# Last keys stored before the second loads, RMS bias inside the logarithm, sliding heads one chunk later, a fourth bank, an early table use, and four output stores

### What does this kernel compute?

```python
h = rmsnorm(x, pre_attn_g)                       # D_MODEL 1024, SEQ 2048
proj = h @ w_in
qa, ka, va, qb, kb, vb, f_logit = jnp.split(proj, SPLITS, axis=-1)
out_a = swa_sink_mixer(qa, ka, va, sinks, rel)   # 8 sliding-window heads, 2 key/value heads
log_f = jax.nn.log_sigmoid(f_logit + fox_forget_b)
out_b = fox_mixer(qb, kb, vb, log_f)             # 8 forgetting heads over all keys
mix = jnp.concatenate([out_a, out_b], axis=-1) @ w_out
x = x + rmsnorm(mix, post_attn_g)
h = rmsnorm(x, pre_ffn_g)
y = conv_ffn(h, w_up, conv_w, conv_b, w_down)    # D_FF 2816, gelu(a) * g
x = x + rmsnorm(y, post_ffn_g)

def rmsnorm(x, g):
    return x * lax.rsqrt(jnp.mean(x * x, axis=-1) + EPS) * g
```

### Which lines change?

It makes seven edits. (1) The stores of the last keys' second half are issued ahead of `second_loads`. (2) The two additions that finish the exponent bias `negF` move from behind the step loop into it, ahead of the last three quarters, behind the first shift. (3) `FIRST_QUARTER` goes from 13 to 17, so that every step of the sliding heads comes four quarters later. (4) The first stage's squares are made one pair later on ScalarE, and its outputs rotate over four PSUM banks for the first units. (5) ScalarE takes the logarithm straight from PSUM with scale 1/D and EPS as bias; VectorE makes the mean behind it, for the Newton step alone. (6) A one-column logarithm follows the last gelu. (7) The output goes out in four stores instead of eight, two from SyncE and two from ScalarE.

```diff
-        act.wait_ge(mean_done, 1)
-        nc.scalar.activation(inv, mean, ACT.Ln).then_inc(root_done, 1)
+        act.wait_ge(summed, 1)
+        nc.scalar.activation(inv, ps_sum[:, 0:WIN], ACT.Ln, scale=1.0 / D, bias=c["eps"][:]).then_inc(root_done, 1)
...
-            if u >= 3:
-                pe.wait_ge(scaled, u - 2)
+            if u >= 4:
+                pe.wait_ge(scaled, u - 3 if u < 7 else u - 2)
...
-                if u == 1 and k == 3:
-
+                if u == 1 and k == 4:
                     pe.wait_ge(gathered, KD - 1)
...
-    FIRST_QUARTER, HEAD_QUARTERS = 13, 28
+    FIRST_QUARTER, HEAD_QUARTERS = 17, 28
...
+        store_k(NB - 1, 1)
         fox["second_loads"](sp)
-        store_k(NB - 1, 1)
...
                 fox["first_shift"](dve)
-        dve.wait_ge(sums_done, NT)
-        nc.vector.tensor_tensor(negF[:], negF[:], c["after"][:], ALU.add).then_inc(sums_done, 1)
+                dve.wait_ge(sums_done, NT)
+                nc.vector.tensor_tensor(negF[:], negF[:], c["after"][:], ALU.add).then_inc(sums_done, 1)
...
+    def store(engine, i):
+
+        engine.wait_ge(y_added, i + 1)
+        engine.dma_start(dram["out"][:, 2 * i:2 * i + 2].rearrange("p k (c n) -> p k c n", c=PARTS_OF_OWN),
+                         own_cols(x1[:, 2 * i:2 * i + 2])).then_inc(stored, 16)
...
-        for i in range(KD // 2):
-            sp.wait_ge(y_added, i + 1)
-            for e in range(PARTS_OF_OWN):
-                sp.dma_start(dram["out"][:, 2 * i:2 * i + 2, e * P:(e + 1) * P],
-                             x1[:, 2 * i:2 * i + 2, e * QC + HALO:(e + 1) * QC]).then_inc(stored, 16)
-        sp.wait_ge(stored, 16 * KD)
+        for i in range(0, KD // 2, 2):
+            store(sp, i)
+        sp.wait_ge(stored, 16 * KD // 2)
...
-            act.wait_ge(mean_done, i + 1)
-            nc.scalar.activation(inv[:, i, 0:n], mean[:, i, 0:n], ACT.Ln).then_inc(root_done, 1)
+            act.wait_ge(*((y_summed, 1) if i == 2 else (summed, i + 1)))
+            nc.scalar.activation(inv[:, i, 0:n], ps_sum[:, 0:n], ACT.Ln, scale=1.0 / D, bias=c["eps"][:]).then_inc(root_done, 1)
...
+            if i == NF:
+                nc.scalar.activation(part[:, 0:1], c["ones"][:, 0:1], ACT.Ln)
...
         root(2)
+        for i in range(1, KD // 2, 2):
+            store(act, i)
```

More of the change, by code:

```diff
@@ L236, in own_programs @@
     ps, ps_dist, ps_sum, ps_v = shared["ps_s"], shared["ps_k"][:, 0], shared["ps_k"][:, 1], shared["ps_v"][:, 0]
+    bank_of = lambda u: shared["ps_v"][:, 1] if u == 3 else ps[:, (u - (u > 3)) % 3]
     both = lambda tile, k: tile[:, :, k]
@@ L365, in scalar @@
                 high(k // 4)
[L366 to L369, removed]
-        act.wait_ge(mean_done, 1)
-        nc.scalar.activation(inv, mean, ACT.Ln).then_inc(root_done, 1)
+            if k:
+                x_square(k - 2)
+                x_square(k - 1)
+        x_square(KD - 2)
+        x_square(KD - 1)
+        high(2)
+        high(3)
+        act.wait_ge(summed, 1)
+        nc.scalar.activation(inv, ps_sum[:, 0:WIN], ACT.Ln, scale=1.0 / D, bias=c["eps"][:]).then_inc(root_done, 1)
         act.wait_ge(root_done, 1)
@@ L392, in gpsimd @@
     def gpsimd(pool):
+        nc.gpsimd.memset(c["eps"][:], EPS)
         nc.gpsimd.memset(c["ones"][:], 1.0).then_inc(made, 1)
@@ L422, in vector @@
                 unit_low(0)
+            if k > 2:
+                add_square(k - 2)
+            if k:
+                add_square(k - 1)
             if k == KD - 2:
                 unit_low(1)
-            if k:
-                add_square(k)
-            add_square(k + 1)
+        add_square(KD - 2)
+        add_square(KD - 1)
         unit_low(2)
-        dve.wait_ge(summed, 1)
+        dve.wait_ge(root_done, 1)
         nc.vector.tensor_scalar(mean, ps_sum[:, 0:WIN], 1.0 / D, EPS, ALU.mult, ALU.add).then_inc(mean_done, 1)
@@ L438, in evacuate @@
             if UNITS[u] == "v":
-                nc.vector.tensor_tensor(value[:], ps[:, u % 3, 0:n], inv, ALU.mult).then_inc(scaled, 1)
+                nc.vector.tensor_tensor(value[:], bank_of(u)[:, 0:n], inv, ALU.mult).then_inc(scaled, 1)
                 return
@@ L444, in evacuate @@
             if u < 2:
-                nc.vector.tensor_tensor(out[:, u % 2], ps[:, u % 3], inv, ALU.mult).then_inc(scaled, 1)
+                nc.vector.tensor_tensor(out[:, u % 2], bank_of(u), inv, ALU.mult).then_inc(scaled, 1)
             else:
-                nc.vector.tensor_tensor(halves(out[:, u % 2, 0:Q]), halves(ps[:, u % 3, 0:Q]), queries(inv), ALU.mult).then_inc(scaled, 1)
+                nc.vector.tensor_tensor(halves(out[:, u % 2, 0:Q]), halves(bank_of(u)[:, 0:Q]), queries(inv), ALU.mult).then_inc(scaled, 1)
             if u == OUTS:
@@ L499, in unit @@
                 if u < 2:
-                    i = three_passes(nc, halves(ps[:, u % 3], BLK), wh[:, k], wl[:, k], both(x_hi, k), both(x_lo, k), k == 0, k == KD - 1)
+                    i = three_passes(nc, halves(bank_of(u), BLK), wh[:, k], wl[:, k], both(x_hi, k), both(x_lo, k), k == 0, k == KD - 1)
                 else:
-                    i = three_passes(nc, halves(ps[:, u % 3, 0:Q]), wh[:, k], wl[:, k], both(x_hi, k)[:, :, BLK - QC:], both(x_lo, k)[:, :, BLK - QC:],
+                    i = three_passes(nc, halves(bank_of(u)[:, 0:Q]), wh[:, k], wl[:, k], both(x_hi, k)[:, :, BLK - QC:], both(x_lo, k)[:, :, BLK - QC:],
                                      k == 0, k == KD - 1)
@@ L1119, in vector @@
                 fox["first_shift"](dve)
-        dve.wait_ge(sums_done, NT)
-        nc.vector.tensor_tensor(negF[:], negF[:], c["after"][:], ALU.add).then_inc(sums_done, 1)
-        dve.wait_ge(sums_done, NT + 1)
-        nc.vector.tensor_tensor(negF[:], negF[:], c["core"][:, 0:NT].rearrange("p (t o) -> p t o", o=1).to_broadcast([P, NT, H]),
-                                ALU.add).then_inc(sums_done, 1)
+                dve.wait_ge(sums_done, NT)
+                nc.vector.tensor_tensor(negF[:], negF[:], c["after"][:], ALU.add).then_inc(sums_done, 1)
+                dve.wait_ge(sums_done, NT + 1)
+                nc.vector.tensor_tensor(negF[:], negF[:], c["core"][:, 0:NT].rearrange("p (t o) -> p t o", o=1).to_broadcast([P, NT, H]),
+                                        ALU.add).then_inc(sums_done, 1)
     def tensor(pe):
@@ L1714, in output_and_mlp @@
     OUT_BANKS = (3, 0, 1, 4, 2, 5, 3, 0)
+    own_cols = lambda tile: tile.rearrange("p k (c n) -> p k c n", c=PARTS_OF_OWN)[:, :, :, HALO:]
     out_bank = lambda j: (ps[:, OUT_BANKS[j]] if OUT_BANKS[j] < US else ps_y[:, OUT_BANKS[j] - US])[:, 0:Q]
+    def store(engine, i):
+        engine.wait_ge(y_added, i + 1)
+        engine.dma_start(dram["out"][:, 2 * i:2 * i + 2].rearrange("p k (c n) -> p k c n", c=PARTS_OF_OWN),
+                         own_cols(x1[:, 2 * i:2 * i + 2])).then_inc(stored, 16)
     def region_free(engine, n):
@@ L1910, in rms @@
             n = OWN if i == 2 else Q
-            nc.vector.tensor_scalar(mean[:, i, 0:n], ps_sum[:, 0:n], 1.0 / D, EPS, ALU.mult, ALU.add).then_inc(mean_done, 1)
             if i == 0:
                 lows(KD + PARTS - 1)
+            dve.wait_ge(root_done, 2 * i + 1)
+            nc.vector.tensor_scalar(mean[:, i, 0:n], ps_sum[:, 0:n], 1.0 / D, EPS, ALU.mult, ALU.add).then_inc(mean_done, 1)
             dve.wait_ge(root_done, 2 * i + 2)
@@ L2119, in build_program @@
             "ident": m.sb("ident", [P, P]), "below": m.sb("below", [P, P]), "ones": m.sb("ones", [P, P]),
-            "eye": m.sb("eye", [P, P], F32R), "gains": m.sb("gains", [P, 4 * KD]),
+            "eye": m.sb("eye", [P, P], F32R), "eps": m.sb("eps", [P, 1]), "gains": m.sb("gains", [P, 4 * KD]),
             "heads": m.sb("heads", [P, 2 * H]), "core": m.sb("core", [P, NT + 1]),
```

### What did one profiled run look like?

The page is one execution under the profiler, slowest core; times in us unless marked ns, Lnnn a source line. Parts: engine busy times, 40 slices in busy tenths (PEclk is TensorE's granted clock), DMA queues, the critical chain, the costliest instruction groups (busy, mean ns, idle before and its releaser), DMA issues.

```text
span 655.9 us, 15236 instructions; the slowest of 8 cores (647.1 to 655.9 us)
## 1 busy us (share of the span) xinstructions
PE 605.6 (92%) x4858; PEld 590.7 (90%) x4858; DVE 442.3 (67%) x867; ACT 297.9 (45%) x552; POOL 44.6 (7%) x114
## 2 busy tenths in 40 slices
PE   0999899999999999988699999998999999999991
PEld 0799899999999999988699999998999999999990
DVE  1887346655657568656367888568897777777754
ACT  3773023333242332211355768284776555566533
POOL 1000211011031200005000000000000000000000
PEclk9999799999999999989699999999999999999996
DMA  7968564455645542229699972362366565555302
GB/s 204 291 203 201 135 200 141 139 154 172 168 145 176 141 147 62 68 68 241 167 276 286 295 241 82 96 218 66 114 203 226 167 197 180 182 185 181 108 1 64
DMA packets 64277, 108.01 MB, mean 165 GB/s; under 512 B 5928, under 2 KB 44744, under 8 KB 62664
## 3 DMA queue, kind: packets, MB, share of 16 engines
q1 hardware_dynamic: 63624, 105.99, 55.1%
q10 hardware_dynamic: 576, 1.05, 0.8%
HBM read 86.67 MB, written 20.35 MB: 163 GB/s over the span
## 4 chain that ended last, share of the span: by engine, by line
PE 79%; DMA 6%; DVE 4%; ACT 3%; issue 3%; SPq 3%; DVEq 0%; ACTq 0%
PE kv_v L1143 13%; PE mlp_units L151 5%; PE mlp_units L150 5%; PE mlp_units L149 5%; PE kv_k L149 5%; PE kv_k L151 4%; PE kv_k L150 4%; PE mlp_y L150 4%; PE mlp_y L149 4%; PE mlp_y L151 4%; PE fox_o L149 2%; PE fox_o L150 2%; PE fox_o L151 2%; DMA q_parts<-own_out_hl 2%; PE kv_steps L1241 2%
## 5 line engine op out<-in xcount | busy, mean ns | idle before, releaser
L1143 PE MATMUL kv_v<-all_parts,attention_x_parts 128*128 128x256 f32 (+1 forms) x768 | 108.7, 292 | 3.4 <-DVE all_first_parts L1000 2.0
L1143 PEld LDWEIGHTS kv_v<-all_parts,attention_x_parts 128*128 128x128 f32 x768 | 99.6, 193 | 4.1 <-issue 3.7
L1813 ACT ACTIVATE all_parts<-all_raw 128x1024 fp32r<-128x1024 f32 x56 | 59.3, 1063 | 36.1 <-PE mlp_units L151 17.6
L149 PE MATMUL kv_k<-attention_x_parts,all_parts 128*128 128x256 f32 x256 | 75.5, 295 | 0.0
L150 PE MATMUL kv_k<-attention_x_parts,all_parts 128*128 128x256 f32 x256 | 72.1, 282 | 0.0
L151 PE MATMUL kv_k<-attention_x_parts,all_parts 128*128 128x256 f32 x256 | 72.0, 281 | 0.0
L1889 DVE TENSOR_TENSOR all_parts<-all_raw,all_parts 128x1024 fp32r<-128x1024 f32 x56 | 68.4, 1221 | 0.7 <-ACT all_parts L1813 0.6
L1460 ACT ACTIVATE fox_prob<-fox_scores,attention_negF 128x260 f32<-128x260 f32 (+1 forms) x128 | 48.2, 422 | 39.9 <-PE fox_scores L1588 35.1
L1083 DVE SCALAR_TENSOR_TENSOR attention_fox_top<-kv_steps,kv_negF,attention_fox_top 128x260 f32<-128x260 f32 (+1 forms) x112 | 45.4, 407 | 25.2 <-PE kv_steps L1241 20.9
L149 PE MATMUL mlp_units<-mlp_h_hi,all_parts 128*128 128x260 f32 x192 | 54.1, 282 | 0.9 <-DVE mlp_h_lo L1923 0.9
L151 PE MATMUL mlp_units<-mlp_h_hi,all_parts 128*128 128x260 f32 x192 | 54.3, 283 | 0.0
(11 more groups left out here) (289 smaller groups left out, 1715.1 us busy)
## 6 DMA issues: line engine op xcount, KB each, us to landing
all_raw<-w_a SPq DMA_DIRECT2D x22, 512.0 KB, 5.3
all_raw<-w_g SPq DMA_DIRECT2D x22, 512.0 KB, 5.5
all_raw<-w_down SPq DMA_DIRECT2D x22, 512.0 KB, 3.6
v_parts<-all_first_parts SPq DMA_DIRECT2D x32, 256.0 KB, 2.5
all_parts<-k_parts SPq DMA_DIRECT2D x8, 896.0 KB, 7.0
all_raw<-xT SPq DMA_DIRECT2D x6, 1024.0 KB, 6.2
all_raw<-x_rows SPq DMA_DIRECT2D x6, 1024.0 KB, 5.5
all_raw<-w_own SPq DMA_DIRECT2D x8, 512.0 KB, 12.0
```

The costliest lines, as they stand in the source:

```text
L149: nc.tensor.matmul(out, w_hi, x_hi, start=start, stop=False)
L1143: i = nc.tensor.matmul(ps_v[:, e, 0:cols.stop - cols.start], x[:, b % 2, k, t * P:(t + 1) * P], w[:, k, cols], start=first, stop=last)
L1813: nc.scalar.activation(w_hi[n % PARTS], raw[:, n % RAWS], ACT.Copy).then_inc(w_hi_done, 1)
```

### What were the times without the change?

| what | value |
|---|---|
| time, median of 3 runs | 658.13 us (657.57 to 658.65) |
| profiled execution, its own time | 657.45 us |
| its span, slowest core (core 4) | 655.9 us; the other cores 647.1 to 653.6 |
| TensorE matmul busy | 605.6 us, 92% of the span |
| VectorE / ScalarE / GpSimd busy | 442.3 / 297.9 / 44.6 us |
| mean granted TensorE clock, core 4 | 0.977 |
| granted clock by 40 slices, in tenths | 9999799999999999989699999999999999999996 |
| key loads by head, 896 KB each, issue to landing | 7.0 us |
| TensorE's score matmul waits for ScalarE's exponent, once near 311 us | 1.3 us |
| chain of waits, by engine | PE 79%, DMA 6%, DVE 4%, ACT 3%, issue 3%, SPq 3% |

### Faster or slower?

Faster: a run takes 0.59% less time than it did.

The changed kernel took 654.18 us (median of 6 runs), the kernel before 657.81 us in the runs beside it. The ratio is 0.9941, with a 95% interval of 0.9921 to 0.9961: faster by 3.9 us, outside the predicted range of 641.5 to 652.5. One of the six runs, at 716.66 us, had one die at a lower clock and is left out of the ratio. In the profiled execution (654.13 us) the eight cores span 638.8 to 652.6 us, core 1 the longest.

A forecast was written before the change was run, and what follows sets the result against it. TensorE's matmuls, filling 92% of the span, were taken as the bound. Terms 6.3 + 6.6 - 2 + 1 + 1.8 gave 13.7 us, taken as 12 since the slowest core may differ: 646.1 us, range 641.5 to 652.5.

The forecast's parts named there:

- The stores ahead of the loads: Start of the forgetting heads: last keys' stores issued about 5 us earlier end VectorE's and TensorE's waits, minus 6.6 us.
- the plus 2 for the loads behind: Start of the forgetting heads: second loads start about 3 us later, head 1's keys may land late, costing 2 us.
- The sliding heads one chunk later: Start of the sliding heads: four projection quarters fill the 3.0 us query wait and spare 3.3 us of half clock, minus 6.3.
- The first stage: Own projections: worth nothing, as TensorE is bound by its matmuls and VectorE's low parts, whose order keeps its sum.
- The exponent bias made earlier: Forgetting heads, near 311 us: making the bias earlier takes away a 1.3 us wait, minus 1 us.
- The end: Behind the last matmul: early logarithm removes the 1.28 us table load, last pair needs one issue, minus 1.8 us.
- The fewer stores: Output stores at the end: the last pair needs one issue instead of two, the other 0.5 us of the 1.8.
- The strongest way to the other side: Start of forgetting heads: head 7 ends later, delaying keys and values of heads 0 and 1; 660 us, chance of slower 0.04.

### Why was the prediction wrong?

The change was forecast to save 12 us and saved 3.9 (ratio 0.9941, interval 0.9921 to 0.9961). The main cause: moving the last keys' stores ahead of the second loads was forecast to bring 6.6 us for a price of 2, and its price ate all of its gain. With the stores put back behind the loads the kernel took 653.16 us, against 654.18 with them ahead, and the stretch from the first forgetting score to the output projection's first sum took 133.1 us against 132.2 (131.9 in the kernel before). Of the forecast sum of 13.7 us the stretch of the forgetting heads lacks all 5.6, the sliding heads about 3.5, and the first stage lost 1.5.

- **The stores ahead of the loads, forecast at 6.6 less 2.** The first half was right: VectorE's wait for the stores fell from 7.5 to 0.9 us on the slowest core and TensorE's wait behind it vanished (3.3 us on the mean of eight cores before). The step that failed is the plus 2 for the loads behind. On the mean of the eight cores (the mean core, below) head 1's keys landed 18.4 us behind the first score instead of 13.4: they were issued 3.5 us later (10.2 us behind it against 6.7), and took 8.2 us to land instead of 6.8, up to 10.3. TensorE waited 3.7 us on the mean core for keys, and up to 5.9, and fell to half clock behind these waits as it had behind the old one (4.9 us lost to it in this stretch against 4.5; in the kernel before it ran at 0.50 until 328.2 us, not 328.6). With the four stores taken out of this stretch, heads 4 to 7 reading other keys there, it fell to 127.2 us and the whole to 649.96. So the stores are worth 5 us, and the order only chooses who waits for them.
- **Why the loads came late.** Most of it is the time of issue. Without the four stores head 1's keys still took 8.1 us to land, and the DMA engines were busier (a share of 0.95 over the 20 us from the first score, against 0.86 with the stores ahead and 0.76 in the kernel before), but the load was issued 6.5 us behind the first score instead of 10.2. The longer landing has another cause: the earlier stores also released the next queries, keys and values earlier, 11.3 us behind the first score on the mean core instead of 15.1. With these held until head 1's keys had landed, those keys took 6.0 us on the mean core, but head 2's came late and the stretch stayed at 132.2 us. No run changed the time of issue alone.
- **The sliding heads one chunk later, forecast at 6.3.** Right in kind, wrong in size: with each head's steps four quarters earlier again, as in the kernel before, the kernel took 657.10 us, 2.9 more. TensorE's wait for head 0's queries was 2.8 us on the mean core, and 0.8 of it was left. The half clock behind it was read on core 4 alone, at 3.3 us; on the eight cores it cost 0 to 3.4 us, 1.8 on the mean. In the changed kernel the whole stretch of the sliding heads lost 0.6, two thirds of it behind another wait: TensorE's waits for low parts of the weights, just ahead, grew from 1.2 to 1.9 us.
- **The first stage, forecast at nothing.** It lost 1.5 us. The sum of VectorE's work was indeed kept, but not what it waits for. Ahead of the second unit's low part VectorE adds the fifth and sixth squares in either order, and ScalarE now makes these behind the last high parts instead of ahead of them. TensorE waited 1.5 us for that low part where it had waited 0.2. With the squares in their old order the stage was back at 40.86 us from 42.33 and the kernel took 651.37 us.
- **The exponent bias made earlier, forecast at 1.** TensorE's 1.3 us wait for the exponent went, and nothing was gained: TensorE reached the next wait, for stores or for keys, that much sooner. The same holds for its clock: with the stores behind the loads and the bias early, the wait for the stores grew from 3.3 to 6.2 us on the mean core while the loss to half clock fell from 4.5 to 3.7.
- **The end, forecast at 1.8.** The sum was right, 16.34 to 14.42 us, and partly by luck. The table load gave its 1.3 us. The fewer stores, forecast at the other 0.5, gave 0.2. The missing part came from a gap of 0.4 us on VectorE that nobody had counted: it went when the mean was made behind the logarithm. The early logarithm and the four stores alone, on the kernel before, made 1.5. The Trainium skill, "ScalarE: Activation LUTs", section "What ACT_TABLE_LOAD costs", gives about 1283 ns for a load of any set, and this trace agrees with 1.28 us. The same section adds a drain of about 1380 ns to each switch; the trace of before shows none here, with the load 0.02 us behind the last copy and the logarithm 0.01 us behind the load.
- **The strongest way to the other side** was that the last sliding head ends later and so delays the loads of heads 0 and 1, for 660 us. Late keys did come, but for another reason: the first forgetting loads left no later (the first keys 8.6 to 9.6 us ahead of the first score, 9.6 before), and the stores in front delayed the rest. It gave back the gain and no more.

What is left over: the time is the slowest core's. In the changed kernel's profiled execution the forgetting stretch took 127.5 us on the fastest core, with no clock lost, and 135.2 to 135.5 on the slowest three, with 6.3 to 8.0 us lost. In the kernel before it was 130.2 to 133.9. A mean that stays equal can hide a worse slowest core.

### What carries over to other kernels?

A store that blocks a buffer and the loads behind it in the same queue are one sum: before reordering them, write down when each load must land, from the moment its reader would arrive without the old wait, when it will be issued in the new order, and what will be released beside it. A wait that a later wait covers is worth nothing alone. The price of a clock drop should be read on every core, as a mean, and not on the slowest one; and an engine's order is only kept when what each of its steps waits for is kept too.

### What did the runs show of the hardware?

The half clock behind a wait is not fixed by the wait's length. Waits of 2.1 to 3.2 us at the same place in the kernel before were followed by 0 to 3.4 us of lost clock on the eight cores: cores 1 and 7 waited 2.6 and 2.8 us and lost nothing, core 4 waited 3.0 us and lost 3.4. The Trainium skill, "TensorE: Matmul & The Clock Gate", section "What's actually happening", says that the gate's window runs free of the kernel, so that the same matmuls meet it at another point; these eight cores agree.

The last logarithm of the changed kernel reads 128x256 from PSUM and takes its bias from a tile; it took 0.53 us, where that of the kernel before, from SBUF and without such a bias, took 0.42. PSUM is not what makes most of this: in the changed kernel's trace activations of 128x256 from SBUF took 0.50 us with a scale from a tile (mean of 48) and 0.42 without one (mean of 22), and squares of 128x512 from PSUM, without one, took 0.60 against 0.62 from SBUF.

A busier set of DMA engines did not mean a later load. With the last four key stores left out of the stretch, the engines' busy share over its first 20 us rose from 0.86 to 0.95 on the mean core, the same load took 8.1 us against 8.2, and TensorE's waits for keys fell from 3.7 to 1.3 us; the load was issued 3.7 us earlier.
